# Signing GpSimd off from a stage before its last stores, and turning the samples' heads behind all state products

## The edit

GpSimd waits for its earlier stores and signs off from the stage right behind its two weight splits, ahead of the stores of all four heads' states, and no longer ahead of the last head's stores alone. TensorE transposes the samples' outputs behind the state products of all four heads, and no longer behind those of the second head. VectorE multiplies them by the gate behind the state updates of all four heads, and no longer behind those of the third head.

```diff
@@ -1606,11 +1606,10 @@
             put(o["p_gla_s"][0, 0].rearrange("h k v -> k h v"), SS)
             lo_of(pool, OUT1)
             lo_of(pool, OUT1 + 1)
+            pool.wait_ge(out_done, outs[0])
+            leave(pool, pool_stage)
             for h in range(GH):
                 pool.wait_ge(l_sn, 1 + 4 * PT + NSEQ * (h + 1))
-                if h == GH - 1:
-                    pool.wait_ge(out_done, outs[0])
-                    leave(pool, pool_stage)
                 for c in range(2):
                     pool.dma_start(o["s_gla_s"][0, 4 * c:4 * c + 4, h].rearrange("b k v -> k b v"),
                                    SIN[h][:, c]).then_inc(row_out[h % 2], 16)
@@ -2118,8 +2117,7 @@
             pe.wait_ge(l_keb, 1)
             for h in range(GH):
                 gla_seq_update(h)
-                if h == 1:
-                    gla_turn(PT)
+            gla_turn(PT)
             leave(pe, pe_stage)
 
             enter(pe, S_OUT1)
@@ -2954,8 +2952,7 @@
                     state = SIN[h][:, b // 4, b % 4]
                     dve.scalar_tensor_tensor(out=state, in0=state, scalar=ecl[:, PT % 2, h, b:b + 1], in1=state_bank(b),
                                              op0=ALU.mult, op1=ALU.add).then_inc(l_sn, 1)
-                if h == GH - 2:
-                    gla_mix(PT)
+            gla_mix(PT)
             leave(dve, dve_stage)
 
             enter(dve, S_OUT1)
```

## The program it belongs to

```
def _gla(q, k, v, log_a, S0):
    ...
    def step(S, inp):
        qc, kc, vc, lac = inp
        cb = jnp.cumsum(lac, axis=1)
        decay = jnp.exp(jnp.where(causal, cb[:, :, None] - cb[:, None, :], -jnp.inf))
        a = jnp.einsum('btshk,bshk->bhts', qc[:, :, None] * decay, kc)
        o = jnp.einsum('bthk,bhkv->bthv', qc * jnp.exp(cb), S) + jnp.einsum('bhts,bshv->bthv', a, vc)
        cl = cb[:, -1]
        S_new = jnp.exp(cl)[..., None] * S + jnp.einsum('bshk,bshv->bhkv', kc * jnp.exp(cl[:, None] - cb), vc)
        return S_new, o
    ...

def _odd_mixer(h, w_in, w_a2, b_a, g_gla, S0):
    ...
    o, S = _gla(q, k, v, log_a, S0)
    o = _head_rmsnorm(o, g_gla) * jax.nn.silu(gg.astype(F32))
    return o.astype(h.dtype), S

x = x + mix @ w_out[layer]
```

## Where the time went without the edit

| | |
|---|---|
| median of 3 runs | 3019.31 us (3018.39 to 3020.09) |
| the profiled execution's time | 3019.08 us |
| its span in the profile | 3016.8 us |
| TensorE busy | 2872.4 us, 95% of the span |
| VectorE busy | 1416.4 us, 47% |
| ScalarE busy | 927.0 us, 31% |
| GpSimd busy | 1078.8 us, 36% |
| share of TensorE in the chain that ended last | 88% |
| mean granted clock of TensorE | 0.977 of full speed |
| TensorE idle before the output projection of the second layer | 10.48 us |

### Its profile

One profiled execution on the slowest core, in us unless ns is written; L12 is line 12 of the kernel. 1 busy time (PEld: TensorE's weight loads), 2 busy tenths in 40 slices (PEclk: granted clock), 3 DMA queues, 4 the chain that ended last, 5 costly groups with the idle time before them and its releaser, 6 DMA issues.

```text
span 3016.8 us, 41189 instructions
## 1 busy us (share of the span) xinstructions
PE 2872.4 (95%) x16802; PEld 2633.1 (87%) x16802; DVE 1416.4 (47%) x1903; ACT 927.0 (31%) x1406; POOL 1078.8 (36%) x608
## 2 busy tenths in 40 slices
PE   5999988898999999999999999989899999999998
PEld 5999977686889889998898999987779998899987
DVE  4510226656345565455624320088336545665453
ACT  3421336444222222222214211255232222222222
POOL 1112344233124444444512132186204344443431
PEclk8999999999999999999999999999899999999999
DMA  3111230143101110111113022022500011100111
GB/s 134 42 43 53 96 125 1 57 127 131 42 15 56 56 30 26 56 56 56 29 49 112 29 105 74 30 93 76 169 29 29 28 56 56 56 28 28 56 63 63
DMA packets 123515, 185.29 MB, mean 61 GB/s; under 512 B 11461, under 2 KB 88481, under 8 KB 122628
## 3 DMA queue, kind: packets, MB, share of 16 engines
q1 hardware_dynamic: 113136, 144.16, 14.8%
q0 software_dynamic: 10128, 39.30, 3.5%
q10 hardware_dynamic: 132, 0.13, 0.0%
HBM read 150.34 MB, written 33.20 MB: 61 GB/s over the span
## 4 chain that ended last, share of the span: by engine, by line
PE 88%; DVE 5%; ACT 3%; issue 2%; POOL 1%; DMA 0%; POOLq 0%; DVEq 0%; ACTq 0%; SPq 0%
PE ps L464 43%; PE ps L661 21%; PE ps L551 7%; PE ps L474 7%; PE ps L741 3%; PE ps L1755 1%; PE ps L1736 1%; DVE small L2647 1%; PE ps L413 1%; PE ps L2061 1%; DVE units L2903 0%; ACT spare L2513 0%; PE ps L1758 0%; DVE units L2916 0%; PE ps L1721 0%
## 5 line engine op out<-in xcount | busy, mean ns | idle before, releaser
L464 PE MATMUL ps<-units_r,split 128*128 128x384 f32 x7344 | 1287.9, 336 | 10.9 <-DVEq L277 10.9
L464 PEld LDWEIGHTS ps<-units_r,split 128*128 128x128 f32 x7344 | 1283.3, 189 | 15.9 <-issue 14.6
L901 POOL TENSOR_TENSOR split<-raw,split 128x1024 fp32r<-128x1024 f32 x98 | 268.3, 2750 | 444.5 <-ACT split L802 444.5
L257 POOL TENSOR_TENSOR split<-raw,split 128x2048 fp32r<-128x2048 f32 x40 | 185.0, 4625 | 486.3 <-ACT split L252 486.3
L967 DVE TENSOR_TENSOR units<-units,ps 128x512 f32<-128x512 f32 x434 | 282.5, 682 | 113.6 <-PE ps L661 113.6
L955 DVE TENSOR_TENSOR units<-units 128x1152 f32<-128x1152 f32 x56 | 106.7, 1906 | 449.8 <-ACT units L799 449.8
L661 PE MATMUL ps<-split,units_r 128*128 128x512 f32 x1344 | 312.1, 391 | 0.0
L661 PEld LDWEIGHTS ps<-split,units_r 128*128 128x128 f32 x1344 | 251.3, 188 | 56.6 <-DVE units L967 3.4
L661 PE MATMUL ps<-split,spare_r 128*128 128x512 f32 x1008 | 242.0, 395 | 0.0
L799 ACT ACTIVATE units<-ps 128x1152 f32<-128x1152 f32 x56 | 63.5, 1135 | 543.3 <-PE ps L464 543.3
L661 PEld LDWEIGHTS ps<-split,spare_r 128*128 128x128 f32 x1008 | 189.1, 188 | 44.4
(11 more groups left out here) (404 smaller groups left out, 3405.7 us busy)
## 6 DMA issues: line engine op xcount, KB each, us to landing
raw<-w_ff SPq DMA_DIRECT2D x64, 1024.0 KB, 5.6
raw<-w_in_even SPq DMA_DIRECT2D x14, 1024.0 KB, 5.3
raw<-w_in_odd SPq DMA_DIRECT2D x12, 1024.0 KB, 5.6
raw<-w_out SPq DMA_DIRECT2D x8, 1024.0 KB, 9.7
units<-x_prompt SPq DMA_DIRECT2D x4, 1536.0 KB, 8.5
stream<-units POOLq DMA_DIRECT2D x1, 4608.0 KB, 14.7
park_gv<-spare POOLq DMA_DIRECT2D x36, 128.0 KB, 2.1
units<-park_gv SPq DMA_DIRECT2D x3, 1536.0 KB, 10.7
```

Source lines behind the costliest of these rows:

```text
L257: pool.tensor_tensor(split[:, n % 2, 1, :], raw[:, n % 2, :], split[:, n % 2, 0, :], ALU.subtract).then_inc(lo_ready, 1)
L464: last = pe.matmul(ps[:, bank + n, 0:GN], weights(slab, a, k, c0, P), h[b][:, k, n * GN:(n + 1) * GN], start=(k == 0 and q == 0), stop=(k ...
L901: pool.tensor_tensor(right_slot(base, slot, 1), src, right_slot(base, slot, 0), ALU.subtract).then_inc(lo_ready, 1)
```

## On the chip

The kernel needs nearly the same time, 0.3% less.

The kernel takes 3010.17 us (median of 7, 3008.01 to 3010.33) where the kernel before took 3018.39 us (median of 7, 3017.47 to 3020.48). The ratio is 0.997, with a 95% interval of 0.996 to 0.998: 8.2 us less.

The account below looks back on a forecast made before the run. The gate before the output projection was taken as the bound: 5.4 us for GpSimd's drain plus 2.6 us for VectorE's end open it about 8 us earlier, giving 3011.3 us, between 3009.0 and 3014.5.

Parts of the forecast that it names:

- 5.4 us for the drain: At the gate before the output projection: GpSimd's drain moves behind the weight splits, so the gate no longer waits 5.42 us.
- 2.6 us for VectorE's end: VectorE idles 2.94 us ahead of the third head; with transposes last, its 32 updates take 12.8 us and end near 2117.0.
- The drain's place: Behind the weight splits, with only the prompt state's store ahead, even a 5.42 us drain would end at 2112.5, before VectorE.
- TensorE's end: Last product possible near 2113.8, transposes finished near 2116.3, ahead of VectorE's updates ending near 2117.0.
- The reload of x: Starts at 2116.56 regardless, wanted by the projection's first addition near 2126.8; 10 us remain, so nothing counted for it.
- Behind the gate: After the gate TensorE is the limit, and the shift of about 8 us should stay.

## Afterwards

### Why the prediction was right

**The main cause.** The kernel before held all engines at a gate for a drain of GpSimd that stood behind stores. VectorE had updated the last state by 2121.05 us, and the drain lasted 5.42 us more. With the sign-off moved alone the stage became 5.30 us shorter, and the kernel took 3012.3 us beside 3018.99 us. The change as a whole made the stage 7.96 us shorter (14.45 for 22.41 us) and the kernel 8.2 us faster, 3010.17 for 3018.39 us. The forecast was 3011.3 us, between 3009.0 and 3014.5: 5.4 us for the drain and 2.6 us for VectorE's end.

**The drain's place.** The prediction took it that a drain behind the weight splits would be over long before VectorE is through, whatever it costs there. It was: GpSimd's next store started 0.36 us behind the update that released it, for 0.31 us before. The one store ahead of the new place, the prompt state's, started at 2094.93 us and landed in 3.9 us, some 9 us before the splits ended at 2107.86; so none of GpSimd's stores was in flight there. What the drain waits for, the prediction left open, and two runs show it. With a memset raising the semaphore in its stead, at the old place behind the same stores, GpSimd answered 0.07 us behind the last update and the stage lost 5.39 us. With only the transposes and the gate multiplication moved, the last update came 4.2 us earlier (12.62 us behind the start of the first for 16.85), but the drain grew to 7.60 us and ended, as before, 0.12 us behind the point at which the third head's stores had landed. The traces do not tell whether the drain waits for the landing itself or for something in GpSimd's own work on these stores that ends with it.

**The order of the transposes.** The prediction gave 2.6 us for VectorE's idle time ahead of the third head; between the sign-off alone and the whole change the stage differs by 2.66 us (17.11 for 14.45). The 32 updates took 12.62 us for a forecast of 12.8. With the sign-off moved and the gate multiplication late, but the transposes in the middle, the idle time was 2.81 us again and the stage 16.94 us, so the term is the transposes'. It counts in full only once the drain is out of the way: with the order alone the stage was 1.26 us shorter, and the kernel took 3016.9 us beside 3018.99 us, with an interval that includes no change (0.9983 to 1.0001). Taking the two terms as a sum was right for both together and would have been wrong for the order alone.

**TensorE's end.** Here a step was mis-sized. The prediction had the third head updated and the last product made near 2113.8 and the transposes through near 2116.3, ahead of VectorE. Counted from the first update, that is 9.6 and 12.1 us. The third head's update came as forecast, at 9.5 us. But the products were through only at 11.6 us (2116.60) and the transposes at 13.5 us (2118.50). TensorE did keep pace with VectorE: pairs of products started every 0.78 us, with the granted clock at 1.00 (2107.48, 2108.26) as with 0.50 (2113.74, 2114.53), where it stood from 2108.6 us on. What was missing is the time of the last pair. It started right when the third head was updated and took 2.1 us at half clock; the first of these pairs took 1.1 us at full clock. The forecast had left 0.5 us for it (2.5 us for this pair and the 1.97 us of transposes). So TensorE was through 1.4 us later than forecast, and more than the 0.7 us of margin that the prediction had counted on was gone: the transposes are now on the chain that ended last. It was luck that this cost so little. The gate multiplication takes the transposes in two halves, and only the second half waited, for 0.17 us.

**The reload of x.** The prediction counted nothing for it, and nothing it was: the first addition waited for its product alone. The stores that now follow each other without a drain did not hold it up either; the reload's transfers took 7.2 us to land for 7.1 before (the median of three).

**Behind the gate.** The prediction had the shift stay as it is. Behind the stage the profiled execution gained another 0.88 us up to the MLP and 0.59 us in it, and had lost 0.83 us ahead of the stage. The first two are accounted for by TensorE's clock: it came back 2.0 us sooner behind the first product of the projection (3.5 us for 5.5), and 1.1 us sooner behind the first of the MLP (3.1 us for 4.2). At a granted clock of 0.50 for 1.00, a microsecond less is worth an estimated half of one, so these are 1.0 and 0.6 us. Whether the change has a part in it is not shown. With only the transposes and the gate multiplication moved, TensorE was idle ahead of the projection as long as before (10.35 us for 10.48), and its clock came back after 3.7 us all the same, which speaks against the shorter idle time as the cause. But in all seven comparisons the median gained more than the stage did, by 0.3 to 2.7 us, and why is open.

### What to carry to other kernels

A stage's sign-off tells the others that an engine's own work is done; placed behind a drain that follows stores, it also tells them that the stores are through, which nobody at this gate needed, as the reload has semaphores of its own. So put the drain behind the last computation and ahead of the stores, and let only what overwrites the stored data wait for them. When two delays stand side by side at a gate, take away the one that ends last first: with VectorE's delay of 2.6 us taken away alone, the gate opened only 1.3 us earlier, as the drain still stood there. And work that only its own stage's end needs goes behind work that another engine is fed by, here the transposes behind the products, even if it then stands on the chain itself.

### What the runs showed of the hardware

A drain of GpSimd behind its own stores lasted until they were through: 5.42 us in the kernel before and 7.60 us with only the transposes and the gate multiplication moved, and ended both times 0.12 us behind SyncE's reload that waits for the same stores. A memset at the same place ran 0.07 us behind the update that released it. In the profile a store's row on GpSimd is 0.75 us long, and its transfer took 4.5 us (the median) to land in the kernel after. The Trainium skill's page "Perfetto Trace Analysis", section "DMA Instruction — SWDGE (GPSIMD)", says that such a row ends when the last descriptor has been generated and not when the data has moved; the trace agrees that the row ends long before the data has landed, with 0.75 for 4.5 us. What ends at that moment, no row here shows.

GpSimd can be held up by stores without a drain, too. In the kernel after the last store waited 7.04 us with nothing to wait for in the program, and started 0.32 us behind the landing of the store two ahead of it (SyncE's reload that waits for it started at 2126.03); with the sign-off moved alone it waited 4.81 us and with the memset in the drain's stead 5.06 us, and started 0.32 and 0.31 us behind the same reload (2126.34 behind 2126.02, 2127.74 behind 2127.43). None of it was on the path.

TensorE's clock came back at different times behind much the same idle time. These are windows of one microsecond on TensorE behind its first product of the projection, of the kernel before (window, its length, busy time and count, granted clock, DMA share, GB/s):

```profile
2133.20:2134.20 1.00, 1.00 (x7) 0.50 1.03 422
2134.20:2135.20 1.00, 1.00 (x8) 0.68 1.05 422
2135.20:2136.20 1.00, 1.00 (x11) 1.00 0.99 406
```

The same of the kernel after:

```profile
2124.10:2125.10 1.00, 1.00 (x7) 0.50 0.99 406
2125.10:2126.10 1.00, 1.00 (x8) 0.71 1.02 418
2126.10:2127.10 1.00, 1.00 (x11) 1.00 0.72 197
```

And with only the transposes and the gate multiplication moved:

```profile
2130.60:2131.60 1.00, 1.00 (x7) 0.50 0.86 258
2131.60:2132.60 1.00, 1.00 (x8) 0.64 0.76 307
2132.60:2133.60 1.00, 1.00 (x11) 1.00 1.05 430
```

Before, TensorE had been idle for 10.48 us and its first product began at 2129.29; the window with 0.68 has 0.36 of its length at full clock, so the clock rose at 2134.84, 5.5 us later. After, the idle time was 3.66 us and the rise, read in the same way, came 3.5 us behind the first product. With only the order changed, the idle time was 10.35 us, nearly that of before, and the rise came 3.7 us behind. In three other kernels with 5.45, 5.20 and 5.14 us of idle time (the sign-off moved alone; the memset; the sign-off moved and the gate multiplication late, with the transposes early) it came 3.4, 4.2 and 4.3 us behind. So the rise did not follow the idle time, as far as one execution of each kernel can show it. What the time at half clock costs can be read from the stretch from the first split to the MLP: 120.12 us with the rise at 5.5 us, 119.55 with 4.2, and 119.24 with 3.5. The Trainium skill's page "TensorE: Matmul & The Clock Gate", section "What's actually happening", says that the throttled clock is the default and that activity releases it. The trace agrees: the granted clock stood at 0.50, which is 1.2 of 2.4 GHz, in each of these kernels until TensorE had been busy again for some microseconds.
